# Merged attention: where the value products and the differential weights stand in a step

## The edit

In each step TensorE's order goes from "turn B, B scores, turn C, C scores (own, cached), B values, C values" to "turn B, B scores, B values, turn C, C scores own, C values, C scores cached". VectorE's order follows the same banks: B rows, B result, C copies of own keys, C result, C copies of cached keys, C maxima. The C weights of the next unit, which stood after the B rows, come last. They take one pass in place of two: the first map is no longer scaled by its reciprocal sum. The second is scaled by lambda times the ratio of the two sums and added, and the 64 result columns are multiplied with the first reciprocal when they are copied out. `crec` has four slots for that, as `brec` has.

```diff
--- before.py
+++ after.py
@@ -237,7 +237,8 @@
         gss, groot, grinv = (small(NT * 26).rearrange("p (t g) -> p t g", t=NT) for _ in range(3))
         hss, hroot, hrinv = (small(NT * 8).rearrange("p (t g) -> p t g", t=NT) for _ in range(3))
         bmax, bsum, brec = (small(8).rearrange("p (s i) -> p s i", s=4) for _ in range(3))
-        cmax, csum, crec = (small(4).rearrange("p (s i) -> p s i", s=2) for _ in range(3))
+        cmax, csum = (small(4).rearrange("p (s i) -> p s i", s=2) for _ in range(2))
+        crec = small(8).rearrange("p (s i) -> p s i", s=4)
         cpart = small(8).rearrange("p (s k i) -> p s k i", s=2, k=2)
         sink8 = small(8)
         lamw = small(64)
@@ -621,27 +622,24 @@
 
                 cu = c_units()
 
-                def c_score(u):
+                def c_score(u, cached):
                     t, h = cu[u]
+                    if cached and t == 0:
+                        return
 
                     def qk(c):
                         g = 2 * h + c
                         r = slice(32 * (g % 4), 32 * (g % 4) + 32)
                         return r, QKT[r, 5 + g // 4, t * P:(t + 1) * P], 7 + g // 4, g // 4
-                    if t == 0:
-                        for c in range(2):
-                            ps = V.open(pe)
-                            r, q, kb, _ = qk(c)
+                    for c in range(2):
+                        r, q, kb, kc = qk(c)
+                        ps = V.open(pe)
+                        if cached:
+                            V.close(pe.matmul(ps[:, 0:P], q, kcc[r, kc, :], start=True, stop=True))
+                        elif t == 0:
                             V.close(pe.matmul(ps[:, 0:P], q, QKT[r, kb, 0:P], start=True, stop=True))
-                        return
-                    for c in range(2):
-                        ps = V.open(pe)
-                        r, q, kb, _ = qk(c)
-                        V.close(pe.matmul(ps[:, :], q, QKT[r, kb, P:N], start=True, stop=True))
-                    for c in range(2):
-                        ps = V.open(pe)
-                        r, q, _, kc = qk(c)
-                        V.close(pe.matmul(ps[:, 0:P], q, kcc[r, kc, :], start=True, stop=True))
+                        else:
+                            V.close(pe.matmul(ps[:, :], q, QKT[r, kb, P:N], start=True, stop=True))
 
                 c_turned = {}
 
@@ -672,17 +670,21 @@
 
                 for u in range(2):
                     scores(u)
-                    c_score(u)
+                    for cached in range(2):
+                        c_score(u, cached)
                 for u in range(len(units)):
                     turn(u)
                     if u + 2 < len(units):
                         scores(u + 2)
+                    if u >= 1:
+                        mixed(u - 1)
                     c_turn(u)
                     if u + 2 < len(cu):
-                        c_score(u + 2)
+                        c_score(u + 2, 0)
                     if u >= 1:
-                        mixed(u - 1)
                         c_mixed(u - 1)
+                    if u + 2 < len(cu):
+                        c_score(u + 2, 1)
                 mixed(len(units) - 1)
                 c_mixed(len(cu) - 1)
                 barrier()
@@ -1064,17 +1066,18 @@
 
                 cu = c_units()
 
-                def c_prep(u):
-                    t, h = cu[u]
+                def c_copy(u, k):
                     s = c_s[:, u % 2]
-                    nk = c_keys(t)
-                    parts = range(0, nk, 512)
-                    for k, k0 in enumerate(parts):
-                        n = min(512, nk - k0)
+                    nk = c_keys(cu[u][0])
+                    k0, n = 512 * k, min(512, nk - 512 * k)
+                    if n > 0:
                         for c in range(2):
                             ps = V.take(v)
                             V.give(v.tensor_scalar(s[:, c, k0:k0 + n], ps[:, 0:n], 1.0, -BIG, ALU.mult, ALU.max,
                                                    accum_out=cpart[:, u % 2, k, c:c + 1]))
+
+                def c_max(u):
+                    parts = range(0, c_keys(cu[u][0]), 512)
                     v.drain()
                     for c in range(2):
                         ins = v.tensor_scalar(cmax[:, u % 2, c:c + 1], cpart[:, u % 2, 0, c:c + 1],
@@ -1086,33 +1089,40 @@
                     s = c_s[:, u % 2]
                     nk = c_keys(t)
                     ce_t.next(v)
-                    v.reciprocal(crec[:, u % 2, :], csum[:, u % 2, :])
-                    v.drain()
-                    tt(crec[:, u % 2, 1:2], crec[:, u % 2, 1:2], lamv[:, 3:4], ALU.mult)
-                    v.tensor_scalar(s[:, 0, 0:nk], s[:, 0, 0:nk], crec[:, u % 2, 0:1], None, ALU.mult)
-                    v.drain()
-                    v.scalar_tensor_tensor(s[:, 0, 0:nk], s[:, 1, 0:nk], crec[:, u % 2, 1:2], s[:, 0, 0:nk],
+                    rec = crec[:, u % 4, :]
+                    v.reciprocal(rec, csum[:, u % 2, :])
+                    v.drain()
+                    v.tensor_scalar(rec[:, 1:2], rec[:, 1:2], csum[:, u % 2, 0:1], lamv[:, 3:4], ALU.mult, ALU.mult)
+                    v.drain()
+                    v.scalar_tensor_tensor(s[:, 0, 0:nk], s[:, 1, 0:nk], rec[:, 1:2], s[:, 0, 0:nk],
                                            ALU.mult, ALU.add).then_inc(c_weights, 1)
 
                 def c_finish(u):
                     t, h = cu[u]
                     ps = V.take(v)
-                    V.give(v.tensor_copy(MIX[:, t, MC + 64 * h:MC + 64 * h + 64], ps[:, 0:64]))
+                    V.give(v.tensor_scalar(MIX[:, t, MC + 64 * h:MC + 64 * h + 64], ps[:, 0:64], crec[:, u % 4, 0:1],
+                                           None, ALU.mult))
 
                 for u in range(2):
                     prep(u)
-                    c_prep(u)
+                    for k in range(2):
+                        c_copy(u, k)
+                    c_max(u)
                 c_mid(0)
                 for u in range(len(cu)):
                     if u + 2 < len(cu):
                         prep(u + 2)
+                    if u >= 1:
+                        finish(u - 1)
+                    if u + 2 < len(cu):
+                        c_copy(u + 2, 0)
+                    if u >= 1:
+                        c_finish(u - 1)
+                    if u + 2 < len(cu):
+                        c_copy(u + 2, 1)
+                        c_max(u + 2)
                     if u + 1 < len(cu):
                         c_mid(u + 1)
-                    if u + 2 < len(cu):
-                        c_prep(u + 2)
-                    if u >= 1:
-                        finish(u - 1)
-                        c_finish(u - 1)
                 finish(len(units) - 1)
                 c_finish(len(cu) - 1)
                 barrier()
```

## What the kernel has to compute

```python
def banded_gqa_attention(q, k, v, k_ctx, v_ctx, sink):   # B, latent tokens
    ...
    p = jax.nn.softmax(jnp.concatenate([s_loc, s_ctx, s_sink], axis=-1), axis=-1)
    p_loc = p[..., :3 * QB].astype(v.dtype)
    p_ctx = p[..., 3 * QB:-1].astype(v.dtype)
    out = (jnp.einsum('bngrqk,bnkgd->bnqgrd', p_loc, vb)
           + jnp.einsum('bngrqp,bpgd->bnqgrd', p_ctx, v_ctx))

def diff_attention(q, k, v, lam):                        # C
    ...
        s = jnp.einsum('bqhcd,bkhcd->bhcqk', qi, k).astype(F32) * scale
        p = jax.nn.softmax(s, axis=-1)
        a = p[:, :, 0] - lam * p[:, :, 1]
        return jnp.einsum('bhqk,bkhv->bqhv', a, vf)
```

## Baseline

| What | Value |
|---|---|
| median of 3 runs | 5256.97 us (5256.11 to 5258.43) |
| the profiled execution | 5254.67 us, its span 5252.9 us |
| TensorE matmul busy (PE) | 4918.8 us, 94% |
| VectorE busy (DVE) | 2883.0 us, 55% |
| ScalarE busy (ACT) | 1609.4 us, 31% |
| GpSimd busy (POOL) | 1221.0 us, 23% |
| chain that ended last | PE 90%, DVE 5% |

### One profiled run, no edit

The page is one execution under the profiler, slowest core; times in us unless marked ns, Lnnn a source line. Parts: engine busy times, 40 slices in busy tenths (PEclk is TensorE's granted clock), DMA queues, the critical chain, the costliest instruction groups (busy, mean ns, idle before and its releaser), DMA issues.

```text
span 5252.9 us, 71388 instructions
## 1 busy us (share of the span) xinstructions
PE 4918.8 (94%) x27494; PEld 4282.2 (82%) x27494; DVE 2883.0 (55%) x7150; ACT 1609.4 (31%) x2520; POOL 1221.0 (23%) x772
## 2 busy tenths in 40 slices
PE   8968789999999999999999686999999999999998
PEld 2946549999999998888829474599999999888887
DVE  1364632895555427777622746238945553377776
ACT  1134222333444422222211332223334443222222
POOL 0000000333222247422200000003332222574221
PEclk8966699999999999999999566999999999999999
DMA  6100011333444469888661001113334444698885
GB/s 262 58 8 1 34 60 52 123 121 113 159 164 157 158 212 310 299 294 296 218 232 58 8 1 57 53 52 120 121 113 157 164 158 166 224 310 298 298 294 206
DMA packets 275009, 812.58 MB, mean 155 GB/s; under 512 B 32008, under 2 KB 100104, under 8 KB 265224
## 3 DMA queue, kind: packets, MB, share of 16 engines
q1 hardware_dynamic: 190604, 525.10, 28.4%
q0 software_dynamic: 45056, 134.38, 7.4%
q10 hardware_dynamic: 39168, 151.01, 7.4%
HBM read 650.47 MB, written 159.91 MB: 154 GB/s over the span
## 4 chain that ended last, share of the span: by engine, by line
PE 90%; DVE 5%; DVEq 2%; ACT 1%; issue 1%; DMA 1%; SPq 0%; POOL 0%; ACTq 0%
PE sbank L489 11%; PE sbank L488 11%; PE sbank L490 11%; PE sbank L873 4%; PE sbank L876 4%; PE sbank L879 4%; PE vbank L873 4%; PE vbank L876 4%; PE vbank L879 4%; PE sbank L854 4%; PE vbank L514 3%; PE vbank L775 3%; DVE AR L919 2%; PE vbank L618 2%; PE vbank L554 2%; PE vbank L553 2%
## 5 line engine op out<-in xcount | busy, mean ns | idle before, releaser
L1747 POOL TENSOR_TENSOR UL<-AR,UH 128x1024 fp32r<-128x1024 f32 x256 | 626.5, 2448 | 3215.6 <-ACT UH L1519 3215.6
L488 PE MATMUL sbank<-HTH,UH 128*128 128x320 f32 x4096 | 1273.4, 311 | 15.2 <-POOL UL L1747 15.2
L489 PE MATMUL sbank<-HTL,UH 128*128 128x320 f32 x4096 | 1267.6, 309 | 0.0
L490 PE MATMUL sbank<-HTH,UL 128*128 128x320 f32 x4096 | 1267.4, 309 | 0.0
L488 PEld LDWEIGHTS sbank<-HTH,UH 128*128 128x128 f32 x4096 | 770.9, 188 | 15.5 <-issue 15.5
L489 PEld LDWEIGHTS sbank<-HTL,UH 128*128 128x128 f32 x4096 | 770.8, 188 | 0.0
L490 PEld LDWEIGHTS sbank<-HTH,UL 128*128 128x128 f32 x4096 | 770.5, 188 | 0.0
L1422 DVE TENSOR_SCALAR AR<-CON,AR 128x128 f32<-128x128 f32 x1024 | 320.8, 313 | 569.4 <-PE sbank L854 569.1
L1529 ACT ACTIVATE AR<-sbank 128x320 f32<-128x320 f32 x512 | 224.3, 438 | 1161.2 <-PE sbank L490 1161.1
L1710 ACT ACTIVATE VH<-AR 128x1024 fp32r<-128x1024 f32 x256 | 271.1, 1060 | 962.4 <-PE vbank L879 961.6
L1741 POOL DMA_INDIRECT AR<-in_v,AR x256 | 343.9, 1343 | 665.6 <-DVE AR L1315 626.3
(11 more groups left out here) (226 smaller groups left out, 7443.2 us busy)
## 6 DMA issues: line engine op xcount, KB each, us to landing
AR<-in_u SPq DMA_DIRECT2D x256, 512.0 KB, 3.2
AR<-in_v SPq DMA_DIRECT2D x256, 512.0 KB, 5.6
hidden<-AR ACTq DMA_DIRECT2D x256, 320.0 KB, 2.2
gates<-AR ACTq DMA_DIRECT2D x16, 4096.0 KB, 12.4
AR<-gates SPq DMA_DIRECT2D x64, 1024.0 KB, 8.3
AR<-hidden SPq DMA_DIRECT2D x256, 256.0 KB, 6.7
AR<-in_w_ada SPq DMA_DIRECT2D x24, 2048.0 KB, 8.4
AR<-in_w_in SPq DMA_DIRECT2D x14, 1472.0 KB, 6.2
```

Of the source, the lines that this page charges most:

```text
L488: pe.matmul(ps, UH[:, b, k, :], HTH[:, k, cols], start=(k == 0), stop=False)
L489: pe.matmul(ps, UH[:, b, k, :], HTL[:, k, cols], start=False, stop=False)
L490: ins = pe.matmul(ps, UL[:, b, k, :], HTH[:, k, cols], start=False, stop=(k == KD - 1))
L1747: g.tensor_tensor(UL[:, b % 2, :, :], UR[b % 2], UH[:, b % 2, :, :].bitcast(F32), ALU.subtract)\
```

## Expected

The order of work between TensorE and VectorE was taken to bound the merged attention. TensorE's work of 264 us plus 25 us idle gave 289 us for 406 us, 117 us less: 5140 us, range 5085 to 5215 us.

## On the chip

The kernel now needs 2.6% less time.

| | before | after |
|---|---|---|
| median | 5256.54 us (5249.82 to 5258.43, 4 runs) | 5113.98 us (5108.57 to 5127.66, 4 runs) |
| ratio | | 0.9735, 95% interval 0.9714 to 0.9756 |
| span of the profiled execution | 5252.9 us | 5125.9 us |

The change makes the kernel 2.65% faster, some 143 us. The profiled execution of after is the longest of its four.

A forecast was written before the change was run, and what follows sets the result against it.

The forecast's parts named there:

- late weights and interleaving together: Merged attention: weights last in VectorE's step and value products spread between scores remove most of TensorE's 61 us idle time.
- The dropped pass: VectorE weights: dropping a pass of 0.55 us over 640 columns in 32 steps saves some 17 us, off the path.
- The clock: Merged attention: without the stop the clock stays mostly up; TensorE's 345 us of work takes 264 us at estimated 0.85.
- the clock fall right behind each stop: TensorE in merged attention, before: clock falls to half after each stop, full only in the stretch behind it.
- The term that was mis-sized: Merged attention: 25 us of TensorE's 61 us idle time stay, where transposes wait for weights or steps begin and end.
- The bounds: Whole kernel: about 5215 us with only idle time removed at unchanged clock; about 5080 us with full clock, no waits.
- The strongest way to a slower kernel: Merged attention: pauseless work at half clock makes TensorE's work 449 us, 43 us more, 5300 us; chance of slower 0.04.

## Review

### Why the prediction was right

**What ended where it should.** Forecast were 5140 us (5085 to 5215), 117 us less; measured are 5113.98 us, 143 us less. The main cause of the outcome is that TensorE no longer pauses before its first value product in each step of the merged attention, and that its clock stays up for it. Over the two attention stages, 408.8 us before and 278.7 us after, its idle time went from 56 us to 3.5 us, and its busy time for the same work from 353 to 275 us, at a mean granted clock of about 0.85 in place of 0.65. That is 53 us and 77 us of the 130 us that these stages lost; in the profiled executions nothing was gained outside them (the whole execution got 127.0 us shorter).

**The pause came from the order of the banks.** The four banks are filled in turn. Before, the bank for the B value products had last held the first C score of the same step. VectorE copied that score out only after the B rows and the C weights, so TensorE waited up to 2.6 us. Now the B value products come ahead of the C scores, and their bank had last held a C score over cached keys, made in the step before. The interleaved order alone, with the weights in two passes at their old place, took 5123.73 us (ratio 0.9748, 0.9732 to 0.9764, where the whole change has 0.9735, 0.9714 to 0.9756). It left two pauses, of 1.1 and 0.9 us, in the first layer's stage. It carries the gain, and a further part for the two edits on the weights can't be seen beside it. The order moves both the B and the C value products forward; whether the B products alone would do was not tested.

**The prediction named late weights and interleaving together, and gave late weights the first place.** With the weights last in VectorE's step, it said, the copies come straight after the B rows. That step was not needed. With the weights made late and nothing else, the kernel took 5175.03 us; late and in one pass, but without the interleaving, 5159.35 us. In both TensorE still paused for about 0.66 us before the B value products in 16 of the 20 steps of the first layer, and the mean clock was 0.75 there. The three edits are alternatives much more than a sum: their gains alone (25 us for one pass, 86 us for late weights, 137 us for the interleaving) add up to 248 us, and together they give 143 us, since each works on the same pause.

**The dropped pass.** The prediction called the long weight pass that is dropped (0.55 us, 32 times) off the path as such. Half right. In the kernel before it stood ahead of the copies, so it was a part of the pause: with the weights in one pass and nothing else the kernel took 5235.95 us, 25 us less, against 17.5 us of passes dropped. Once the bank order is changed no gain from it can be seen.

**The clock.** It was forecast that the clock would stay mostly full, at a mean of 0.85 by estimate, and that TensorE's work would shrink by 81 us, from 345 to 264 us; it shrank by 77 us, at 0.90 and 0.80. The mean of 0.85 had no row behind it, so that it came out so exactly is in part luck. That the clock is worth time by itself is shown by the kernel before with useless matmuls of 1.77 us in its pause: 5162.26 us, 99 us faster, at 0.98 and 0.94. The prediction let the clock fall right behind each stop. The trace of before is less regular: the 16 instructions of the B value products took from 1.97 to 3.65 us right behind stops of 1.07 to 2.62 us. The Trainium skill, in "TensorE: Matmul & The Clock Gate", section "A second HAM failure mode: psum-queue depth-cycling", says that short idle times between groups of matmuls, from cycling through PSUM banks, can make the clock go back and forth between its two levels. The traces agree in that the clock went back and forth with pauses of 0.66 us in most steps, with a mean of 0.75 in the first layer, and stayed at 1.00 from 366 to 469 us after the change, almost without pauses.

**The term that was mis-sized.** 25 us of 61 us were set for idle time left in the two stages, so 36 us of pauses were to go; 53 us went, and 3.5 us are left. That is 17 us more than forecast, and the clock gave 4 us less, which makes the 130 us in place of 117 us. No row stood behind the 25 us; of the waits of the C turn for its weights, which it named, 1.1 and 1.7 us are left in the two layers. A walk through one step, the durations on TensorE against the bank that each piece opens, could have told how much waits; it was not made. The bounds are loose too: with all 61 us of idle time removed at an unchanged clock the sum gives 5196 us and with 36 us 5221 us, where the prediction had 5215 us, and with a full clock and no waits it gives 5075 us for 5080 us. The measured time lies between.

**The danger that came in part.** The strongest way to a slower kernel was work without a pause at the half clock throughout, 5300 us. It did appear, but only in part: from 2893.0 to 2938.7 us of the profiled execution TensorE was busy all the time at 0.50, and a step with three B and five C key blocks took 12.4 us there and 6.9 us after the clock had risen.

### What to carry to other kernels

With banks handed round in a fixed ring, write down for every fill which earlier fill it reuses, and what the reader does before it empties that one. Here one reuse came too soon, and moving the value products forward removed nearly every pause. With eight fills a step on four banks half of the reuses still lie within the step (the C values take the bank of the second B score), and they do no harm, because VectorE empties those banks in time. Price a pause of TensorE twice: here 53 us of pauses came with another 77 us that the same matmuls took at a lower clock. Whether the clock is a part of it can be tested cheaply: fill the pause with matmuls that produce nothing and see whether the kernel gets faster.

### What the hardware showed that was not expected

- With a pause of about 0.66 us once in a step of 7.5 to 11 us, in the old order of scores and products, the mean clock was 0.75, with TensorE busy 146 of 159 us; with pauses of up to 2.6 us it was 0.65, and almost without pauses 0.90, all in layer one. The short pause does not always bring it down: in the same run the clock was 1.00 from 410 to 425 us and 0.68 from 380 to 395 us, with the same pause in the steps of both. What decides between them was not tested.
- Busy throughout is not enough for the full clock at once. TensorE ran 45.7 us without idle time at 0.50 at the start of the attention in layer two. The first steps there have one key block in their products, but the last two, 24.7 us, are steps with three B and five C key blocks, and the same kind of step ran at 1.00 right behind them. The Trainium skill, in "TensorE: Matmul & The Clock Gate", section "Part 1: The HAM clock gate", ties the full clock to sustained activity; here TensorE was busy by the profile for 45.7 us and the clock did not rise, and the measurement decides. Why it rose late was not tested.
- When the clock rises differs between executions. With the interleaved order alone it was 0.98 from 2909 to 2938 us in layer two, in a run of 5109.45 us; the profiled execution of after, at 0.50 until 2938.7 us, took 5127.66 us. I take this as the likely reason for the wide spread of these two kernels (5108.57 to 5135.29 us), while the one with filled pauses stayed within 5159.99 to 5163.51 us. The mean granted clock of whole executions goes the same way (0.953 at 5109.45 us, 0.947 at 5135.29 us). The reason itself was not tested.
